# Recurrence of a hybrid backbone: 64-row products from unpadded queries, one merge a level, and directions opened during the turn of the keys

**Trace summary.** How to read it: one execution, slowest core, us unless ns; L and a number is a source line. 1 busy time by engine, 2 the same in 40 slices (tenths; PEclk the granted TensorE clock), 3 DMA queues, 4 the chain that set the end, 5 groups by cost and what they waited for, 6 DMA issues and landing times.

```text
span 4924.5 us, 75651 instructions
## 1 busy us (share of the span) xinstructions
PE 4558.7 (93%) x25798; PEld 3852.3 (78%) x25798; DVE 3128.9 (64%) x6247; ACT 1534.1 (31%) x2757; POOL 1843.9 (37%) x1918
## 2 busy tenths in 40 slices
PE   8889889999999987999999977899999978999997
PEld 6659778999989975666666565788899977888886
DVE  2663554767558866666666646555575775777777
ACT  2233441544422334000000033333253454233232
POOL 1110220000157767777777301022000045776742
PEclk9999999999999999999999997899999999999999
DMA  4331112656659982999999822212465734999997
GB/s 161 103 120 52 39 69 107 201 191 211 203 200 393 396 307 84 387 386 387 394 403 400 314 107 77 70 58 67 146 218 166 226 130 138 360 360 355 361 359 261
DMA packets 316700, 1103.74 MB, mean 224 GB/s; under 512 B 59393, under 2 KB 108673, under 8 KB 267873
## 3 DMA queue, kind: packets, MB, share of 16 engines
q1 hardware_dynamic: 165024, 648.09, 37.2%
q0 software_dynamic: 151488, 453.35, 24.5%
HBM read 1037.13 MB, written 62.03 MB: 223 GB/s over the span
## 4 chain that ended last, share of the span: by engine, by line
PE 76%; DVE 7%; POOL 6%; issue 5%; ACT 3%; DMA 2%; POOLq 1%; ACTq 0%; DVEq 0%; PEldq 0%; SPq 0%
PE PS L1352 18%; PE PS L1277 16%; PE PS L1361 9%; PE PS L1376 7%; PE PS L1222 6%; POOL arena L671 4%; PE PS L939 3%; PE PS L937 3%; PE PS L1180 3%; PE PS L1259 2%; PE PS L1019 2%; PE PS L998 1%; DMA arena<-in_experts,arena 1%; POOLq L406 1%; POOL arena L677 1%
## 5 line engine op out<-in xcount | busy, mean ns | idle before, releaser
L671 POOL DMA_INDIRECT arena<-hx,arena x768 | 821.8, 1070 | 604.6 <-POOLq L406 332.8
L1277 PE MATMUL PS<-hS,wS 128*128 128x256 f32 x7680 | 961.1, 287 | 33.2 <-ACT wS L1677 20.7
L1277 PEld LDWEIGHTS PS<-hS,wS 128*128 128x128 f32 x7680 | 941.0, 194 | 45.1 <-issue 20.2
L1352 PE MATMUL PS<-hS,ring 128*128 128x256 f32 x4096 | 927.5, 380 | 9.9 <-POOLq L406 9.9
L1352 PEld LDWEIGHTS PS<-hS,ring 128*128 128x128 f32 x4096 | 778.8, 190 | 173.6 <-issue 60.3
L2471 DVE SCALAR_TENSOR_TENSOR PS<-arena,PS 128x1024 f32<-128x1024 f32 x462 | 593.4, 1284 | 112.4 <-DMA arena<-in_experts,arena 98.5
L677 POOL DMA_INDIRECT arena<-in_experts,arena x465 | 467.8, 1006 | 328.2 <-DVE PS L2471 214.9
L2501 DVE TENSOR_TENSOR wS<-ring,wS 128x1024 fp32r<-128x1024 f32 x320 | 391.7, 1224 | 300.3 <-ACT wS L1677 245.7
L2471 DVE SCALAR_TENSOR_TENSOR PS<-spare,arena,PS 128x1024 f32<-128x1024 f32 x300 | 386.0, 1287 | 173.5 <-DMA spare<-in_experts,arena 161.6
L1361 PE MATMUL PS<-ring,arena 128*128 128x512 f32 x1024 | 460.2, 592 | 0.0
L1795 ACT ACTIVATE arena<-PS 128x256 f32<-128x256 f32 x256 | 98.7, 386 | 1132.2 <-PE PS L1352 1132.2
(11 more groups left out here) (331 smaller groups left out, 6355.7 us busy)
## 6 DMA issues: line engine op xcount, KB each, us to landing
ring<-in_experts SPq DMA_DIRECT2D x256, 1024.0 KB, 7.9
ring<-in_experts SPq DMA_DIRECT2D x384, 512.0 KB, 5.0
ring<-in_wcat SPq DMA_DIRECT2D x80, 1024.0 KB, 4.9
hx<-arena SPq DMA_DIRECT2D x384, 128.0 KB
ring<-in_wq SPq DMA_DIRECT2D x40, 1024.0 KB, 4.9
arena<-in_rpb POOLq DMA_DIRECT2D x96, 128.0 KB, 2.6
arena<-hx,arena POOLq DMA_INDIRECT x768, 6.3
arena<-xs POOLq DMA_DIRECT2D x20, 512.0 KB, 7.6
```

Of the source, the lines that this page charges most:

```text
L671: pool.indirect_dma_start(out=aX[n][:, k:k + 1], out_offset=None, in_=src, in_offset=bass.IndirectOffsetOnAxis(ap=at[:, k:k + 1], axis=0)) ...
L1277: mm = pe.matmul(bank[6 + c % 2][:, 0:PASS], u[:, k, :], hS[:, h, k, :], start=(part == 0 and k == 0), stop=(part == 2 and k == KD - 1))
L1352: mm = pe.matmul(bank[c % 2][:, 0:PASS], u[:, k, :], hS[:, 0, k, :].bitcast(F32), start=(k == 0), stop=(k == KD - 1))
```

**Starting point.**

- Time, median of 3: 4924.99 us
- Profiled execution: its own time, its span: 4926.12 us, 4924.5 us
- PE, PEld busy: 4558.7 us (93%), 3852.3 us (78%)
- DVE, ACT, POOL busy: 3128.9 us (64%), 1534.1 us (31%), 1843.9 us (37%)
- PE busy in 153 to 211 us, the first pass of layer 0 (58.00 us): 43.07 us, granted clock 0.85
- DVE busy in the same stretch: 39.87 us
- PE, DVE busy in 3080 to 3140 us, the last pass of layer 1 (60.00 us): 45.18 us, 41.32 us, granted clock 0.80

**Reference program.**

```python
def gla_chunk_scan(q, k, v, log_f, s0):
    # S_t = diag(f_t) S_{t-1} + k_t v_t^T, o_t = S_t^T q_t, chunkwise
    ...
    def step(S, inp):
        qc, kc, vc, gc = inp
        b = jnp.cumsum(gc, axis=2)
        b_last = b[:, :, -1:, :]
        decay = jnp.exp(jnp.where(tri, b[:, :, :, None, :] - b[:, :, None, :, :], -jnp.inf))
        scores = jnp.einsum('bhtd,bhsd,bhtsd->bhts', qc, kc, decay)
        o = jnp.einsum('bhts,bhse->bhte', scores, vc) + jnp.einsum('bhtd,bhde->bhte', qc * jnp.exp(b), S)
        S = jnp.exp(b_last)[:, :, 0, :, None] * S + jnp.einsum('bhsd,bhse->bhde', kc * jnp.exp(b_last - b), vc)
        return S, o

def _hgrn2_gates(z, lb):
    log_f = jnp.logaddexp(jnp.log(lb), jnp.log1p(-lb) + jax.nn.log_sigmoid(z))
    k = (1.0 - lb) * jax.nn.sigmoid(-z)
    return _heads(log_f, HG_HEADS), _heads(k, HG_HEADS)
```

**Change tried.** Queries are stored without the zero padding that had put the two heads' rows in separate columns. So `ops` writes them with one operation on 128 partitions in place of two on 64, and a level's product is made per head from 64 rows, each head into its own bank of PSUM. `Asc` has 8 block slots per head in place of 6, so that one masked copy a level covers both heads, with the two unused slots between them. The opening of a pass (copies and the first exponentials and logarithms) becomes `open_direction`, and is called for the next pass after `st_ops` on VectorE and after the copy of the turned keys on ScalarE.

```diff
-            Qt = [view(W2 + (2 + i) * TOK, TOK) for i in range(2)]
-            Asc = view(W2 + 6 * TOK, 2, NB, P)
+            Qt = [view(W2 + 2 * TOK + i * NB * 64, NB * 64) for i in range(2)]
+            Asc = view(W2 + 5 * TOK, 2, 8, P)
-        sig = KhT
+        sig = Dl[1]
...
# TensorE, one level
-                            for c in range(fb, NB):
-                                mm = pe.matmul(PS[lv % 3][:, c * P:(c + 1) * P], Kt[lv % 2][:, c * P:(c + 1) * P],
-                                               Qt[lv % 2][:, c * P:(c + 1) * P], start=True, stop=True)
+                            for e in range(2):
+                                own = slice(64 * e, 64 * e + 64)
+                                for c in range(fb, NB):
+                                    mm = pe.matmul(bank[2 * (lv % 3) + e][:, c * 64:(c + 1) * 64],
+                                                   Kt[lv % 2][own, c * P:(c + 1) * P], Qt[lv % 2][own, c * 64:(c + 1) * 64],
+                                                   start=True, stop=True)
...
# ScalarE
+                def open_direction(pr, dr):
+                    if dr == 0:
+                        act.wait_ge(s["hg_qarg"], pr + (2 * l + 1))
+                        link(act.activation(sig[:, own], sig[:, own], ACT.Exp))
+                        link(act.activation(sig[:, own], sig[:, own], ACT.Ln, bias=1.0))
+                        act.activation(sig[:, own], sig[:, own], ACT.Exp, scale=-1.0).then_inc(s["hg_qexp"], 1)
+                    act.wait_ge(s["hg_absz"], 4 * l + 2 * pr + dr + 1)
+                    link(act.activation(t_s, t_s, ACT.Exp))
+                    act.activation(t_s, t_s, ACT.Ln, bias=1.0).then_inc(s["hg_lsig"], 1)
...
                         act.activation(KhT, PS[0][:, 0:TOK], ACT.Copy).then_inc(s["st_kht"], 1)
+                        if (pr, dr) != (1, 1):
+                            open_direction(pr + dr, 1 - dr)
                         take_late(each - 2)
                         take_late(each - 1)
...
# VectorE, start of the stage
                 for i in range(2):
-                    dve.memset(Qt[i], 0.0)
                     last = dve.memset(Kt[i], 0.0)
...
# VectorE, ops(lv)
-                            for e in range(2):
-                                own = slice(64 * e, 64 * e + 64)
-                                dve.tensor_tensor(qh[own, :, e], E[qs][own], ql[own], ALU.mult)
+                            dve.tensor_tensor(qh, E[qs], lv_halves(chunks3(q_s)[:, fb:], lv)[qs], ALU.mult)
...
# VectorE, merge(lv), lv >= 0
-                            for e in range(2):
-                                    dst = lv_halves(Asc[:, e, fb:], lv)[1 - dr]
-                                    ...
-                                last = dve.copy_predicated(dst, mk, src)
+                                span = slice(fb, 8 + NB)
+                                n = 8 + NB - fb
+                                mk = lv_halves(masks[:, dr, lv:lv + 1, :], lv)[1 - dr].broadcast_to([P, n, P >> (lv + 1), 1 << lv])
+                                src = PS[lv % 3].rearrange("p (x b h) -> p x b h", x=16, h=1 << lv)[:, span]
+                                last = dve.copy_predicated(lv_halves(Asc.rearrange("p e c t -> p (e c) t")[:, span], lv)[1 - dr], mk, src)
...
# VectorE, end of a pass, ahead of the wait for the state products
                         dve.memset(Sh[:, 0, :], 0.0)
+                        if (pr, dr) != (1, 1):
+                            dve.wait_ge(s["st_ops"], n_(1, 1))
+                            open_direction(pr + dr, 1 - dr)
                         dve.wait_ge(s["st_u"], n_(1, 1))
```

More of the change, by code:

```diff
@@ L225, in build @@
         Dl = [view(W2 + i * TOK, TOK) for i in range(2)]
-        Qt = [view(W2 + (2 + i) * TOK, TOK) for i in range(2)]
-        Kt = [view(W2 + (4 + i) * TOK, TOK) for i in range(2)]
-        Asc = view(W2 + 6 * TOK, 2, NB, P)
+        Qt = [view(W2 + 2 * TOK + i * NB * 64, NB * 64) for i in range(2)]
+        Kt = [view(W2 + (3 + i) * TOK, TOK) for i in range(2)]
+        Asc = view(W2 + 5 * TOK, 2, 8, P)
         Qh, Kh, KhT = (view(W2 + (8 + i) * TOK, TOK) for i in range(3))
@@ L1551, in _ @@
                 own = slice(fb * P, TOK)
+                def open_direction(pr, dr):
[7 more added lines that the diff above has]
+                    act.activation(t_s, t_s, ACT.Ln, bias=1.0).then_inc(s["hg_lsig"], 1)
+                open_direction(0, 0)
                 for pr in range(2):
@@ L1555, in n_ @@
                             return pr * (2 * per_dir) + (4 * l + dr) * per_dir + k
[L1557 to L1564, removed]
                         act.wait_ge(s["hg_karg"], n_(1, 1))
@@ L2191, in save, with open_direction @@
                     dve.wait_ge(s["st_saved"], count)
+                def open_direction(pr, dr):
+                    if dr == 0:
+                        link(dve.tensor_copy(q_s[:, at0:], hgF[:, pr, at0:]))
+                        dve.tensor_scalar(sig[:, at0:], q_s[:, at0:], -1.0, 80.0, ALU.mult, ALU.min).then_inc(s["hg_qarg"], 1)
+                    dve.tensor_copy(lbst[:, dr, :], small[:, pr * 2 + (92 + 4 * dr):pr * 2 + (94 + 4 * dr)])
+                    link(dve.tensor_copy(z_s, hgF[:, 2 + 2 * dr + pr, :]))
+                    dve.scalar_tensor_tensor(out=t_s, in0=z_s, scalar=-1.0, in1=z_s, op0=ALU.mult, op1=ALU.min
+                                             ).then_inc(s["hg_absz"], 1)
+                open_direction(0, 0)
                 for pr in range(2):
@@ L2196, in n_ @@
                             return pr * (2 * per_dir) + (4 * l + dr) * per_dir + k
[L2198 to L2205, removed]
                         if dr == 0:
@@ L2227, in _ @@
                             save(0, 1)
-                        dve.memset(Asc[:, :, fb:], 0.0)
+                        dve.memset(Asc[:, :, fb:NB], 0.0)
                         link(dve.memset(ones, 1.0))
@@ L2253, in ops @@
                             E = lv_halves(chunks3(Dl[lv % 2])[:, fb:], lv)
-                            qh = Qt[lv % 2].rearrange("p (c e b h) -> p c e b h", c=NB, e=2, h=1 << lv)[:, fb:]
-                            ql = lv_halves(chunks3(q_s)[:, fb:], lv)[qs]
-                            for e in range(2):
-                                own = slice(64 * e, 64 * e + 64)
-                                dve.tensor_tensor(qh[own, :, e], E[qs][own], ql[own], ALU.mult)
+                            qh = Qt[lv % 2].rearrange("p (c b h) -> p c b h", c=NB, h=1 << lv)[:, fb:]
+                            dve.tensor_tensor(qh, E[qs], lv_halves(chunks3(q_s)[:, fb:], lv)[qs], ALU.mult)
                             dve.tensor_tensor(lv_halves(chunks3(Kt[lv % 2])[:, fb:], lv)[ks], E[ks],
@@ L2270, in merge @@
                             dve.memset(small[:, 159:160], 0.0)
-                            for e in range(2):
-                                if lv >= 0:
-                                    dst = lv_halves(Asc[:, e, fb:], lv)[1 - dr]
[L2274 to L2281, removed]
-                                last = dve.copy_predicated(dst, mk, src)
+                            if lv >= 0:
+                                span = slice(fb, 8 + NB)
[3 more added lines that the diff above has]
+                                last = dve.copy_predicated(lv_halves(Asc.rearrange("p e c t -> p (e c) t")[:, span], lv)[1 - dr], mk, src)
+                            else:
+                                mk = masks[:, dr, LEVELS, :].unsqueeze(1).broadcast_to([P, nb, P])
+                                for e in range(2):
+                                    last = dve.copy_predicated(Asc[:, e, fb:NB], mk, chunks3(PS[1 + e][:, 0:TOK])[:, fb:])
                             last.then_inc(s["lv_used"], 1)
```

**Estimate beforehand.** VectorE in turn with TensorE bounds the levels, a VectorE-ScalarE chain the openings. Openings 12 + 14, memsets 2 and levels 4 make 32 us, less 5 for product order: 4898 us, between 4883 and 4915.

**Outcome.** Slower: a run takes 0.51% more time than it did.

The changed kernel takes 4952.38 us (median of 8 runs, 4946.08 to 4958.85) against 4925.88 us for the kernel before on the same chips (median of 8): a ratio of 1.0051, 95% interval 1.004 to 1.0062. It is slower by about 26 us.

A forecast was written before the change was run, and what follows sets the result against it.

The forecast's parts named there:

- The opening: Between passes, three openings a layer: work moved into VectorE's idle time saves about 12 us in layer 0, 14 in layer 1.
- The dropped memsets: In the recurrence stages, memsets no longer needed: about 2 us saved.
- The queries and the merge: In a level: queries cost 0.56 us less, merge 0.1 to 0.2 us more in layer 0; layer 1 saves nothing.
- Its time stays: A level's product on TensorE: 24 instructions replace 12 at unchanged time, from 1.55 us for 24 against 1.60 for 12.
- 5 us for this order: Levels' products: 5 us taken off the gain because one head after the other is dearer than L1132's alternating products.
- The other side: Levels' products at twice 1.6 us: 28 layer 0 levels add about 1.6 us each, layer 1 half; about 4955 us, slower 0.04.

**Why the prediction was wrong.**

The main cause: a level's products were made over 64 rows, all blocks of one head and then all of the other. In this order they cost half as much again as alternating ones at the full clock, and TensorE's granted clock in layer 0's recurrence fell from 0.91 to 0.82. With the two heads alternating and nothing else changed, the kernel took 4905.44 us in place of 4952.38. The moved opening alone took 4900.22 us, the rest of the change alone 4986.21 us, against 4925 us before.

- **The opening, 12 us in layer 0 and 14 in layer 1: right.** The gaps between passes shrank by 13.9 and 15.2 us, and the opening alone gained 25 us (9.5 of it in layer 0's stage, where the levels of two passes grew by 2.5 us, and 14.9 in layer 1's).
- **The dropped memsets, 2 us: near.** The levels of the first pass begin 1.6 us earlier after the barrier in each layer, 3.2 us in all.
- **The queries and the merge: right in size.** The queries cost 0.58 us a level in place of 1.16. The one merge costs 48.0 us of VectorE for 28 levels of layer 0, the two before 42.2: 0.2 us a level more. VectorE does have less to do, but that never reached the time, since it then waited for TensorE.
- **"Its time stays": the step that failed.** The forecast held that a level's product would take what it took before, and took its price from the last products of a pass, 24 instructions over 64 rows in 1.55 us. Those alternate between heads. The new ones do not, and took 2.18 us a level (4.36 for two on end), where the kernel before took 1.46 (2.92 for two). The sum allowed 5 us for this order, which was far too little. In layer 0 the two engines had been nearly even inside the levels: VectorE waited 3.0 us in all ahead of its merges, and TensorE 9.3 us for VectorE ahead of its products. TensorE's tiles and products then grew by 51 us, and VectorE waited 47.1 us ahead of its merges; the levels grew by 33.2 us and the ends of the passes by 13.2. With the order alone changed, the same 48 instructions took 2.90 us in place of 4.36. The Trainium skill, page "TensorE: Matmul & The Clock Gate", section "Part 3: Packing small matmuls — row/col tiling", says that a weight load overlaps running matmuls only if its row group differs. The trace agrees in its times: it is the order with both halves in turn that took 2.90 us, and the one with the same half in succession that took 4.36.
- **The clock was left out altogether.** This is the second thing that failed, a term that the forecast never named. In layer 0's recurrence the 384 instructions of the modulation tiles, which the change leaves alone, took TensorE 108.0 us in place of 86.8: 21 us from the clock alone. The products took 79.6 us in place of 49.6. An estimate: at the full clock they would take 672 x 0.091 = 61 us (by 4.36 us for 48), and those before 336 x 0.122 = 41 us (by 2.92 us for 24). So of the 51 us that tiles and products grew by, some 20 are the products' own price and some 31 the clock. The tile behind the levels stands in each pass ahead of the value products, so the end of the pass grew too, from 7.8 to about 11 us in layer 0 and from 7.0 to 7.8 us to 9.5 to 10.5 in layer 1. (Where the products were made over 128 rows and the clock stayed high, it was 8.6 us in layer 0.)
- **The other side named the right place and the wrong reason.** It had the products at twice their time in all 28 levels of layer 0, and half of that in layer 1, for 4955 us (its own terms, 45 and 22 us, make 67 and not "some 60"). They took 1.49 times at the full clock (4.36 against 2.92 us for two levels), and the clock did the rest. That 4955 lies so near the measured 4952 is luck. The forecast gave slower a chance of 0.04, on two rows that differed in the very thing that mattered, the order.

What the unpadded queries and the one merge are worth in the better order is not clear of noise: with alternating heads the kernel took 4905.44 us, with the opening alone 4900.22, ratios to the kernel before of 0.9959 (0.9945 to 0.9973) and 0.9954 (0.9937 to 0.997), which overlap. In the traces, the levels of layer 1 are 1.2 us a pass shorter with alternating products than with the opening alone, but the end of the pass (8.2 to 9.8 us in place of 7.0 to 7.8) gives that back.

**What to carry to other kernels.**

A price taken from a row holds only for the same order on the engine: products of 64 rows that alternate between the two halves of the array, and the same products on one half in succession, are different prices (0.060 and 0.091 us an instruction here). Where half of the rows are left idle, look at the granted clock of the whole stretch and at operations that the change does not touch: when they grow, the clock has fallen. And where two engines are nearly even, as VectorE and TensorE were here (3.0 and 9.3 us of waiting in four passes), a cut on the one is worth next to nothing, while what is added to the other shows almost at once.

**What the runs showed of the hardware.**

TensorE's clock fell while the engine was busy. These are products and modulation tiles in the second pass of layer 0, in the changed kernel and, below it, in one that differs only in making the products over all 128 rows:

```profile
246.45 3.61 PE L1076 MATMUL PS<-ring,sT 128*2 128x256 f32 x16
...
250.37 4.60 PE L1103 MATMUL PS<-arena 64*128 64x64 f32 x48 [0.30 <-DVE arena L2268]
...
255.19 4.59 PE L1103 MATMUL PS<-arena 64*128 64x64 f32 x24 [0.22 <-DVE arena L2268]
...
259.71 6.01 PE L1076 MATMUL PS<-ring,sT 128*2 128x256 f32 x16
```

```profile
247.72 3.62 PE L1076 MATMUL PS<-ring,sT 128*2 128x256 f32 x16
...
251.64 8.22 PE L1102 MATMUL PS<-arena 128*128 128x64 f32 x72 [0.30 <-PE PS L1076]
...
259.79 3.62 PE L1076 MATMUL PS<-ring,sT 128*2 128x256 f32 x16
```

In both the engine had not paused for more than 0.30 us since 236 us. With 64 rows, one head after the other, the clock fell to 1.2 GHz between 250 and 260 us: the last 24 products took 4.59 us where 2.18 is their price at 2.4 GHz, and the tile 6.01 in place of 3.61. With 128 rows the tile took 3.62 us.

The page "TensorE: Matmul & The Clock Gate" of the Trainium skill, section "Part 1: The HAM clock gate (the "warmup" mystery)", says that the clock goes by how busy the engine has been of late. Busy time alone does not tell these runs apart: in the stage of layer 0, with 64-row products one head after the other the engine was busy 223 us of 249 and the clock was 0.82, with 128-row products 212 of 234 and 0.93. With the heads alternating it was busy less, 185 of 216, and the clock was 0.88.

Rows at work are not all of it either. In the first pass of layer 1, which begins at the half clock, the 128-row products ran 24.15 us on end at 1.2 GHz, and the clock came back only in the modulation tile behind them. Over the whole stage the clock was 0.71 with them, 0.73 with the 64-row ones. What exactly the clock goes by was not tried further.
